# A decoder layer on eight cores: two first-norm rows per pass moved behind the mix, output projection started with the pool's chunks

## The chip, the cores and the metric

The kernel runs on all 8 cores of one Trainium2 chip, each core with its own prompt sequence and its own 16 sample sequences; the cores exchange nothing. The time is the device time of the slowest core in microseconds. Each core has TensorE (PE, matmuls into PSUM), VectorE (DVE), ScalarE (ACT), GpSimd (POOL) and SyncE (SP, which only issues DMAs here). Each engine works through its own list of instructions in order; engines meet through semaphores.

## The reference

One layer of a hybrid decoder, then a last norm. Cut to what matters:

```python
h = rmsnorm(x, norm1_g);  z = h @ w_in                   # zx, zg, zp, 512 each
xc = causal_dwconv(zx, 4 taps)
r, i = sigmoid(xc @ wa + ba), sigmoid(xc @ wx + bx)      # block diagonal heads
a = exp(-8 * r * softplus(-lam));  b = sqrt(1 - a*a) * (i * xc)
hl = scan(h_t = a_t * h_{t-1} + b_t)
lru_out = hl * gelu(zg)
pool_out = causal pooling of zp (windows 2, 4, 8, 16) @ wg * scale
x = x + concat([lru_out, pool_out]) @ w_out
u = causal_dwconv(rmsnorm(x, norm2_g) @ ffn_up, 3 taps)
x = x + (gelu(u_gate) * u_val) @ ffn_down
y = rmsnorm(x, final_g)
```

A core has 2048 prompt tokens and 128 sample tokens, model width 1024, hidden width 3072.

## The kernel before

The 2176 tokens of a core are 17 rows of 128 tokens (row j; row 3 holds the sample tokens). Everything up to the second norm runs in five passes (k = 0 to 4) over token segments of 384 + 128, 448, 448, 448 and 320 tokens. `N1_OF[k]` lists the rows whose first norm feeds segment k: (0..3), (4..7), (8, 9, 10), (11..14), (15, 16). `O_OF[k]` lists the rows whose output projection is complete with segment k: (0..3), (4, 5, 6), (7..10), (11, 12, 13), (14, 15, 16).

The order on each engine is written out by hand. Pass k holds the projection of segment k's input and the end of segment k-1's recurrence:

- TensorE: `w_in_mm(k, 0..3)` (L790, the zx chunks), then per row `zp_mm` (L813) and `band_mm` (L827 to L837, the pooling), then `gates_mm` (L801) and the zg chunks by `w_in_mm(k, 4..7)`, in pass 1 also `fold_mm` (L861, pool weights folded into `w_out`), then `w_out_mm(k-1, j)` (L874) for the three or four rows of `O_OF[k-1]`. A tile of it is 16 matmuls: two halves of 512 columns by eight chunks of 128, four of the LRU branch (H) and four of the pool (mixP).
- VectorE: the conv taps of segment k (`taps`, L1249, 12 instructions), the cast that feeds the gates (`cast`, L1278), `recurrence(k-1)` in two pairs of chunks (L1292, the scan L1310, the mix L1323, which writes the LRU chunks into H and counts `v_mix`), `f1(k)` (L1284), the second norm of one row left over (`n2_xn`, L1232), the first norm of the later rows of `N1_OF[k+1]` (`n1_xn`, L1217), then the additions `x1_add` (L1223, projection plus residual) and second norms of `O_OF[k-1]`. The first two rows of `N1_OF[k+1]` are normed earlier: rows 8 and 9 in pass 1 after the cast, rows 11, 12 and rows 15, 16 at the end of passes 1 and 2, so in front of the taps of passes 2 and 3.
- ScalarE (all by L979): identity copies that begin the taps (`conv_id`), copies out of PSUM, tanhs of the gates (which wait for the scan of the segment before), gelu of zg, exp, square root, and the squares of both norms. Changes of function need an ACT_TABLE_LOAD.
- POOL: the two small instructions of each norm's 1/rms (L596, L598), the squares of the decay (L651), the weight loads.
- SP: in order, for pass k: the transposes of the first two rows of `N1_OF[k+1]` (`turn_n1`, L492), the x loads of two rows of `N1_OF[k+2]` (`load_xa`, L472), the transpose of the left-over second norm (`turn_n2`, L487) and a residual load (`load_xb`, L478), the transposes of the later rows of `N1_OF[k+1]`, more x loads, then per projected row its spill to DRAM (L482), its transpose and a residual load. From row 8 on, the normed rows reach the transposed buffer H through these DMA transposes; `w_in_mm(k+1)` waits until all rows of its segment have landed.

PSUM is eight banks, given out in a fixed rotation; a matmul group waits until the former user of its bank has been read. `Eng.wait_ge` leaves out a wait that the engine has already passed. After the passes come the up projection with its three-tap conv (L890, L896, L1375), and the down projection (L958). The up projection over the last tokens waits for the transposes of the second norm of all 17 rows.

## Time and profile before

| | us |
|---|---|
| median of 3 runs | 771.13 (771.08 to 771.73) |
| the profiled execution | 769.0 |
| its span on the slowest core (core 7) | 767.4 |
| spans of the 8 cores | 763.2 to 767.4 |

| engine | busy us | share of the span |
|---|---|---|
| PE | 709.1 | 92% |
| DVE | 497.3 | 65% |
| ACT | 370.9 | 48% |
| POOL | 245.2 | 32% |

All rows are of core 7. Times count from the first instruction of the core. The passes are the first 215 us or so: pass 1 from about 55 us, pass 2 from 104, pass 3 from 140, pass 4 from 184. In a timeline row stand the start, the time drawn, the engine, line and operation, output and inputs with their shapes, how many instructions are merged, and in brackets how long the engine was idle before it and what released it. Shares of busy time are averages over stages with different limits, so the stages are read one by one.

### The profile page before, as it was taken

To read this page: it belongs to the slowest core of one execution; us is meant where nothing else is said; L and a number is where in the kernel's file an instruction comes from. 1 tells how busy PE (TensorE), PEld (TensorE's weight loads), DVE (VectorE), ACT (ScalarE), POOL (GpSimd) and SP (SyncE) were. 2 spreads that over 40 slices of the span, in tenths; PEclk is the share of its full clock that TensorE was granted. 3 is DMA by queue.
4 is the path that set the end of the run, shared out by engine and by line. 5 is a ranking of instruction groups with operands and counts; after the bars stand their busy time and mean duration, and the time that the engine had idled before them with its cause. 6 is when DMAs were issued, how large, how long until landed. Compare 5 with 4: busy or idle time off the path is not lost.

```text
span 767.4 us, 11377 instructions; the slowest of 8 cores (763.2 to 767.4 us)
## 1 busy us (share of the span) xinstructions
PE 709.1 (92%) x3720; PEld 354.4 (46%) x3720; DVE 497.3 (65%) x733; ACT 370.9 (48%) x605; POOL 245.2 (32%) x263
## 2 busy tenths in 40 slices
PE   1888898979699899999999999999999999999995
PEld 1343343435344455555555555555554444444442
DVE  2648679786898888878887878887884042222222
ACT  4499778775754555555545555555552011111011
POOL 5053123404144345525534434433435010000000
PEclk9999899999999999999999999999999999999998
DMA  9998385919995166236144134044038653233321
GB/s 202 179 298 148 107 182 145 226 27 156 230 243 153 50 83 83 27 58 82 18 67 56 11 45 56 4 53 56 2 56 165 125 184 113 87 111 111 109 83 55
DMA packets 77161, 81.41 MB, mean 106 GB/s; under 512 B 31247, under 2 KB 61583, under 8 KB 77086
## 3 DMA queue, kind: packets, MB, share of 16 engines
q0 software_dynamic: 35472, 24.55, 25.9%
q1 hardware_dynamic: 41630, 56.13, 25.4%
q8 instruction: 30, 0.49, 0.3%
q14 instruction: 29, 0.24, 0.1%
HBM read 79.30 MB, written 19.32 MB: 129 GB/s over the span
## 4 chain that ended last, share of the span: by engine, by line
PE 68%; DVE 10%; issue 8%; ACT 5%; DMA 5%; POOL 2%; DVEq 0%; SPq 0%; ACTq 0%; POOLq 0%
PE ps L896 33%; PE ps L958 20%; PE ps L890 9%; PE ps L874 4%; ACT sb_arena L979 4%; DMA sb_H<-ffn_down 3%; DVE sb_arena L1310 3%; DMA sb_xa<-xp 1%; DVE sb_arena L1375 1%; PE ps L790 1%; DVE sb_arena L1249 1%; DVE sb_arena L1217 1%; ACT L979 1%; DVE sb_arena L1292 1%; DVE sb_arena L1232 1%
## 5 line engine op out<-in xcount | busy, mean ns | idle before, releaser
L1375 DVE SCALAR_TENSOR_TENSOR sb_arena<-ps,sb_vecs,sb_arena 128x832 f32<-128x832 f32 (+4 forms) x384 | 284.7, 773 | 63.8 <-ACT sb_arena L979 53.6
L896 PE MATMUL ps<-sb_H,sb_xa 128*128 128x418 bf16 (+1 forms) x1536 | 274.6, 339 | 2.5 <-DMA sb_H<-sb_arena 2.5
L979 ACT ACTIVATE sb_arena<-ps,sb_vecs 128x512 f32<-128x512 f32 (+3 forms) x164 | 151.1, 924 | 158.3 <-PE ps L896 134.8
L896 PEld LDWEIGHTS ps<-sb_H,sb_xa 128*128 128x128 bf16 x1536 | 150.2, 98 | 125.2 <-issue 3.3
L979 ACT ACTIVATE sb_arena<-sb_arena 128x832 f32<-128x832 f32 (+5 forms) x126 | 102.8, 831 | 191.0 <-DVE sb_arena L1431 158.2
L641 POOL TENSOR_TENSOR sb_arena<-sb_arena 128x832 bf16<-128x832 f32 (+1 forms) x72 | 125.0, 1736 | 192.2 <-ACT sb_arena L979 152.7
L596 POOL TENSOR_SCALAR sb_stats<-sb_stats 128x1 f32<-128x1 f32 x51 | 17.3, 338 | 249.3 <-ACT sb_arena L979 249.0
L890 PE MATMUL ps<-sb_H,sb_xa 128*128 128x512 bf16 x384 | 86.6, 379 | 0.0
L1431 DVE TENSOR_TENSOR sb_arena<-ps,sb_arena 128x1024 f32<-128x1024 f32 x17 | 20.8, 1224 | 93.5 <-PE ps L958 93.5
L958 PE MATMUL ps<-sb_arena 128*128 128x512 bf16 x340 | 78.9, 379 | 0.0
L958 PE MATMUL ps<-sb_H,sb_arena 128*128 128x512 bf16 x340 | 78.0, 379 | 0.8 <-DMA sb_H<-ffn_down 0.8
L790 PE MATMUL ps<-sb_H,sb_arena 128*128 128x451 bf16 (+4 forms) x320 | 63.4, 353 | 5.5 <-ACT sb_arena L979 2.5
L979 ACT ACTIVATE sb_arena<-ps 128x32 f32<-128x32 f32 (+7 forms) x160 | 51.2, 338 | 14.3 <-PE ps L813 9.6
L890 PEld LDWEIGHTS ps<-sb_H,sb_xa 128*128 128x128 bf16 x384 | 37.6, 98 | 43.7
L958 PEld LDWEIGHTS ps<-sb_H,sb_arena 128*128 128x128 bf16 x340 | 33.2, 98 | 41.1 <-issue 1.2
L958 PEld LDWEIGHTS ps<-sb_arena 128*128 128x128 bf16 x340 | 33.3, 98 | 40.1
L1434 DVE SCALAR_TENSOR_TENSOR sb_arena<-sb_arena,sb_stats,sb_xa 128x1024 f32<-128x1024 f32 x17 | 21.8, 1284 | 42.7 <-POOL sb_stats L598 42.7
L790 PEld LDWEIGHTS ps<-sb_H,sb_arena 128*128 128x128 bf16 x320 | 31.0, 99 | 35.0 <-issue 9.9
L874 PE MATMUL ps<-sb_arena,sb_H 128*128 128x512 bf16 x136 | 37.5, 401 | 8.9 <-DVE sb_H L1323 6.4
L651 POOL TENSOR_TENSOR sb_arena<-sb_arena 128x448 f32<-128x448 f32 (+2 forms) x20 | 20.0, 1023 | 63.2 <-ACT sb_arena L979 63.2
L874 PE MATMUL ps<-sb_arena 128*128 128x512 bf16 x136 | 36.9, 396 | 0.0
L958 PE MATMUL ps<-sb_xa,sb_arena 128*128 128x512 bf16 x136 | 34.9, 379 | 0.0
(79 smaller groups left out, 504.1 us busy)
## 6 DMA issues: line engine op xcount, KB each, us to landing
sb_xa<-ffn_up POOLq DMA_DIRECT2D x24, 512.0 KB, 10.9
x1s<-sb_arena SPq DMA_DIRECT2D x17, 512.0 KB, 5.0
sb_arena<-x1s SPq DMA_DIRECT2D x17, 512.0 KB, 4.1
y<-sb_arena SPq DMA_DIRECT2D x17, 512.0 KB, 2.9
sb_xa<-xp SPq DMA_DIRECT2D x16, 512.0 KB, 7.4
sb_arena<-xp SPq DMA_DIRECT2D x16, 512.0 KB, 5.0
sb_arena<-ffn_down POOLq DMA_DIRECT2D x5, 512.0 KB, 14.3
sb_arena<-w_in POOLq DMA_DIRECT2D x2, 1024.0 KB, 24.9
```

The lines of the kernel that those rows point to most:

```text
L641: e.tensor_tensor(out=actT[:, pr, c0:c0 + L], in0=acc_u[u % NACC][:, 0, 0:L], in1=acc_u[u % NACC][:, 1, 0:L], op=ALU.mult).then_inc(s["p_g ...
L651: e.tensor_tensor(out=a2[c][:, 0:L], in0=tr[c][:, 0:L], in1=tr[c][:, 0:L], op=ALU.mult).then_inc(s["p_a2"], 1)
L790: ins = e.matmul(bk[:, 0:L + h], lhsT=w_in_bf[:, kc, m * 128:(m + 1) * 128], rhs=H[:, kc, col - h:col + L], start=(kc == 0), stop=(kc == 7))
L874: ins = e.matmul(bk[:, half * 512:half * 512 + 512], lhsT=at, rhs=w_out_bf[:, kc, half * 512:half * 512 + 512], start=(kc == 0), stop=(kc ...
L890: ins = e.matmul(bk, lhsT=wt[:, kc, :], rhs=H[:, kc, 0:512], start=(kc == 0), stop=(kc == 7))
L896: ins = e.matmul(bk[:, SLOT_AT + n0 * i:SLOT_AT + n0 * i + UP_N[i]], lhsT=wt[:, kc, :], rhs=H[:, kc, c0 + n0 * i:c0 + n0 * i + UP_N[i]], s ...
L958: ins = e.matmul(bk[:, half * 512:half * 512 + 512], lhsT=actT[:, c, j * 128:(j + 1) * 128], rhs=wd_of(c, half), start=(c == 0), stop=(c = ...
L979: return e.activation(out=out, in_=in_, func=func, **kw)
L1310: e.tensor_tensor_scan(out=a2[c][:, 0:L], data0=tr[c][:, 0:L], data1=ti[c][:, 0:L], initial=0.0 if k == 0 else oh[:, c, 0:1], op0=ALU.mult ...
L1375: e.scalar_tensor_tensor(out=o_, in0=i_, scalar=vcol(V_FCW, a * 48 + ch), in1=o_, op0=ALU.mult, op1=ALU.add).then_inc(s["v_ut"], 1)
L1431: e.tensor_tensor(out=xr[j % 3], in0=two_of(("down", j))[:, :], in1=xr[j % 3], op=ALU.add).then_inc(s["v_yadd"], 1)
L1434: e.scalar_tensor_tensor(out=yb[j % 2], in0=xr[j % 3], scalar=stat(2, j, 2), in1=gfr, op0=ALU.mult, op1=ALU.mult).then_inc(s["v_yst"], 1)
```

## The change

On VectorE, the first norms of the first two rows of `N1_OF[k+1]` in passes 1, 2 and 3 are placed behind `recurrence(k-1)`, that is behind the mix, and ahead of `f1(k)`. Before, rows 8 and 9 stood between the cast and the recurrence of pass 1, and rows 11, 12 and 15, 16 at the end of the pass before, in front of the taps. SP's list is the same; its transposes of these rows wait for the norms.

On TensorE, each tile of the output projection begins with the four pool chunks of both halves, which need no `v_mix`, and then takes the four LRU chunks one by one, each after a wait for its own mix and for both halves.

```diff
                     q.wait_ge(s["a_pout"], j + 1)
-                    q.wait_ge(s["v_mix"], 4 * k + 4)
                     for half in range(2):
-                        for kc in range(8):
-                            at = H[:, kc, col:col + 128] if kc < 4 else mixP[:, kc - 4, col:col + 128]
-                            ins = e.matmul(bk[:, half * 512:half * 512 + 512], lhsT=at, rhs=w_out_bf[:, kc, half * 512:half * 512 + 512],
-                                           start=(kc == 0), stop=(kc == 7))
+                        r = slice(half * 512, half * 512 + 512)
+                        for kc in range(4, 8):
+                            e.matmul(bk[:, r], lhsT=mixP[:, kc - 4, col:col + 128], rhs=w_out_bf[:, kc, r], start=(kc == 4), stop=False)
+                    for kc in range(4):
+                        q.wait_ge(s["v_mix"], 4 * k + kc + 1)
+                        for half in range(2):
+                            r = slice(half * 512, half * 512 + 512)
+                            ins = e.matmul(bk[:, r], lhsT=H[:, kc, col:col + 128], rhs=w_out_bf[:, kc, r], start=False, stop=(kc == 3))
                     ins.then_inc(s["pe_wout"], 1)
...
                         cast(k)
-                    if k == 1:
-                        n1_xn(n1[0])
-                        n1_xn(n1[1])
                     if k == 0:
...
                         recurrence(k - 1, (2, 3))
+                        for j in n1[:2]:
+                            n1_xn(j)
                         f1(k)
...
                             x1_add(o[3])
-                    if 0 < k and k + 2 < NSEG:
-                        for j in N1_OF[k + 2][:2]:
-                            n1_xn(j)
```

## Rows read from the trace of the kernel before

**Rows 1.** Waits of TensorE: who waited for whom, us in total, times, longest.

```profile
PE ps L874 <- DVE sb_H L1323: 6.4, 3, 2.8
PE ps L896 <- DMA sb_H<-sb_arena: 2.5, 1, 2.5
```

**Rows 2.** The chain that ended last, in order of time: start, us, what.

```profile
251.76 3.38 DMA sb_H<-sb_arena
...
255.63 17.08 PE ps L896 x96
```

**Rows 3.** Timeline of VectorE, pass 1.

```profile
69.31 2.48 DVE L1217 SCALAR_TENSOR_TENSOR sb_arena<-sb_xa,sb_stats,sb_arena 128x1024 bf16<-128x1024 f32 x2
...
94.24 1.23 DVE L1223 TENSOR_TENSOR sb_arena<-ps,sb_arena 128x1024 f32<-128x1024 f32 x1 [5.80 <-PE ps L874]
```

**Rows 4.** Timeline of ScalarE, pass 1: table load and tanhs of the gates.

```profile
74.81 1.28 ACT L979 ACT_TABLE_LOAD   x1 [1.10 <-DVE sb_arena L1310]
...
81.59 1.16 ACT L979 ACTIVATE sb_arena<-ps,sb_der 128x448 f32<-128x448 f32 x2 [0.58 <-DVE sb_arena L1310]
83.66 1.16 ACT L979 ACTIVATE sb_arena<-ps,sb_der 128x448 f32<-128x448 f32 x2 [0.92 <-DVE sb_arena L1310]
```

**Rows 5.** Timeline of TensorE: starts of the projections and of w_in in pass 3.

```profile
87.77 1.86 PE L874 MATMUL ps<-sb_arena,sb_H 128*128 128x512 bf16 x4 [2.21 <-ACT sb_arena L979]
...
128.90 1.02 PE L874 MATMUL ps<-sb_arena,sb_H 128*128 128x512 bf16 x4 [1.62 <-DVE sb_H L1323]
...
140.39 6.29 PE L790 MATMUL ps<-sb_H,sb_arena 128*128 128x451 bf16 x32 [0.98 <-DMA sb_H<-sb_arena]
...
168.07 1.51 PE L874 MATMUL ps<-sb_arena,sb_H 128*128 128x512 bf16 x4 [1.97 <-DVE sb_H L1323]
...
204.40 1.02 PE L874 MATMUL ps<-sb_arena,sb_H 128*128 128x512 bf16 x4 [2.80 <-DVE sb_H L1323]
```

**Rows 6.** Timeline of ScalarE, pass 2: the fourth identity copy.

```profile
110.78 0.73 ACT L979 ACTIVATE sb_arena<-ps,sb_vecs 128x448 f32<-128x448 f32 x1 [0.81 <-PE ps L790]
```

**Rows 7.** Timeline of VectorE: taps of pass 2, rows 13 and 14, taps of pass 3.

```profile
110.36 7.18 DVE L1249 SCALAR_TENSOR_TENSOR sb_arena<-ps,sb_vecs,sb_arena 128x448 f32<-128x448 f32 x12
...
132.00 3.83 DVE L1217 SCALAR_TENSOR_TENSOR sb_arena<-sb_xa,sb_stats,sb_arena 128x1024 bf16<-128x1024 f32 x2
...
149.19 7.18 DVE L1249 SCALAR_TENSOR_TENSOR sb_arena<-ps,sb_vecs,sb_arena 128x448 f32<-128x448 f32 x12
```

**Rows 8.** Timeline of SP's DMA issues in pass 2 (drawn time is the issue).

```profile
119.41 1.02 SPq L472 DMA_DIRECT2D sb_xa<-xp  x2
132.18 1.23 SPq L487 DMA_TRANSPOSE sb_H<-sb_arena  x1
...
134.36 3.64 SPq L492 DMA_TRANSPOSE sb_H<-sb_arena  x2
```

**Rows 9.** DMA queues from 134 to 141 us (share of 16 engines), then landing at L492.

```profile
q1 hardware_dynamic: 2919, 1.70, 100.7%
...
DMA to landing us min/median/max: 3.1/4.5/5.9
```

**Rows 10.** Table by stretch: us, busy of PE, PEld, DVE, ACT, POOL; PEclk, DMA.

```profile
88.00:94.00 6.00, 6.00 (x17) 2.13 (x16) 0.45 (x1) 3.53 (x5) 3.60 (x4) 0.55 0.70 210
...
168.00:172.40 4.40, 4.33 (x13) 1.68 (x14) 3.27 (x5) 4.37 (x7) 1.50 (x2) 0.61 0.00 0
```

**Rows 11.** Timeline of VectorE, passes 3 and 4: additions and start of the last recurrence.

```profile
173.48 1.23 DVE L1223 TENSOR_TENSOR sb_arena<-ps,sb_arena 128x1024 f32<-128x1024 f32 x1 [2.22 <-PE ps L874]
176.94 1.23 DVE L1223 TENSOR_TENSOR sb_arena<-ps,sb_arena 128x1024 f32<-128x1024 f32 x1 [2.23 <-PE ps L874]
...
186.45 1.23 DVE L1223 TENSOR_TENSOR sb_arena<-ps,sb_arena 128x1024 f32<-128x1024 f32 x1 [0.71 <-DMA sb_arena<-xp]
...
211.57 1.23 DVE L1223 TENSOR_TENSOR sb_arena<-ps,sb_arena 128x1024 f32<-128x1024 f32 x1 [2.23 <-PE ps L874]
...
213.90 0.89 DVE L1292 SCALAR_TENSOR_TENSOR sb_arena<-sb_arena 128x320 f32<-128x320 f32 x2
```

## The prediction, made before the change was run

> **What bounds the kernel now.** I read the views in this order: granted clock and waits of TensorE, the chain that ended last, then the timelines of the five passes (the loop over k), engine by engine. From 255.63 us TensorE runs almost without a gap to the end; what it waits for there is the transpose of the last normed row, issued at 251.76 us [rows 1, 2]. So the question is by how much the change brings that instant forward. Before it, in passes 1 to 4, no engine is full: VectorE's order decides, because the scans feed ScalarE's tanhs, these free the banks of TensorE, and TensorE's output projection (L874) waits for VectorE's mix (L1323): 6.4 us in three waits, 1.62, 1.97 and 2.80 us [rows 1, 5]. VectorE in turn waits for the projection at its x1 additions (L1223) [rows 3, 11]. The cycle has slack in one place and none in another, so each pass is worked out by itself. Shifts are against the same instant of the trace of before; s is what is accumulated.
>
> **Pass 1: two normed rows leave the place before the recurrence.** Two L1217 take 2.48 us as drawn [rows 3]; a follower starts just before their drawn end, so 2.4 is taken. ScalarE stands behind them three times: 1.10, 0.58 and 0.92 us for the scans [rows 4], together 2.60. With the scans 2.4 earlier these waits nearly vanish, the last folded chunk is written 2.4 earlier, and that is what the first projection waits for (2.21 us, ends at 87.77) [rows 5]. The mix was long done there, so pool-first gains nothing in this pass. The rows now stand behind the mix, where VectorE had 5.80 us idle before x1_add(0) at 94.24 [rows 3]; the first norm of row 10 may wait up to 1 us for row 8's transpose, covered too. Their transposes and two x loads move about 13 us later on SP's queue, still over 10 us before pass 2 needs them. Term: -2.4 (bounds -2.0 and -2.6).
>
> **Pass 2: rows 11 and 12 leave the place before the taps.** Twelve taps take 7.18 us from 110.36, 0.593 each [rows 7]. The fourth chunk's first tap needs the identity copy that ends at 110.78 + 0.73 = 111.51 [rows 6]; nine taps stand from it on, so the cast can begin at 116.9 instead of 117.5: only 0.55 of the 2.4 is gained, since the projection's pace takes over. The mix, 0.2 us ahead of the projection at 128.90 [rows 5], ends at 128.1 instead of 128.7. TensorE, free at 127.3 - 0.55 = 126.7, starts with eight pool matmuls (a tile of 16 is 3.46 us, the distance of the additions at 173.48 and 176.94 [rows 11], so 0.216 each and 1.7 together) and finds every chunk mixed: the three tiles end at 137.1 instead of 139.4, a gain of 2.3 us on TensorE.
>
> It is given back. Behind the mix now stand rows 11, 12 (2.4), then f1, the second norm of row 3, rows 13 and 14. These last two took 3.83 us together and ended at 135.8 [rows 7]; now 2.4 - 0.55 = 1.85 later, 137.7. All four transposes must land before w_in of pass 3 can start, which already waited 0.98 us for the last one and started at 140.39 [rows 5]. SP's queue is passed in order: transposes 11 and 12, x loads 15 and 16 (which stood at 119.41 in a quiet stretch), transpose of row 3, a residual load, transposes 13 and 14 [rows 8]. An SP issue of a transpose takes 1.23 to 1.83 us there; transpose 14 was issued at 134.36 + 1.9 = 136.3 and w_in started 4.1 later, with SP's transfers at 100.7% of the DMA engines in that stretch [rows 5, 8, 9]. Now its issue is at 138.4 and 2 transposes and 2 loads more stand in the same stretch. By the nearest rows landing takes 3.1 to 5.9 us [rows 9]: 141.5 to 144.3, and 142.9 is taken (near the loaded row, 4.5). So TensorE is idle for 5.8 us, from 137.1 to 142.9.
>
> **Clock.** Rows show stretches at the 1.2 GHz level after TensorE had idled for 2 us with shorter gaps before: 88 to 94 us at 0.55 and 168 to 172.4 at 0.61 [rows 10]. A matmul stretch of 6.0 us at 0.55 does the work of about 3.3, loss 2.7; 4.4 us at 0.61 loses 1.7. An idle of 5.8 us is longer than any of these, so I take a fall, at 2.2 us (bounds 0 and 3.4, the latter for a core whose fall lasts longer than these). The Trainium skill, "TensorE: Matmul & The Clock Gate", section "Why this matters for your kernels", names long idle gaps between bursts of matmuls as what sends TensorE back to half rate. It speaks against this change in pass 2; the trace's two falls agree with its direction, and no row here has a gap as long. Without a fall the total would be 2.2 us better (a rival below).
>
> **Pass 3.** w_in takes 6.2 us from its start [rows 5], the fourth identity copy 0.8 more [rows 6], nine taps 5.35: the cast can start at 142.9 + 2.2 + 12.3 = 157.4 instead of 149.19 + 7.11 = 156.3 [rows 7]. That the rows 15 and 16 no longer stand before the taps is used up by this. Shift +1.1 (bounds: earliest landing without a fall 141.5 + 12.3 = -2.5; latest with a long one 144.3 + 3.4 + 12.3 = +3.7). TensorE's work from the start of w_in to the projection took 168.07 - 1.97 - 140.39 = 25.7 us [rows 5] with some 2.5 of gaps for VectorE and ScalarE, so 23.1 at full pace; it ends at 142.9 + 2.2 + 23.1 = 168.2 and the mix at 167.8 + 1.1 = 168.9: the pool matmuls fill the difference and the wait of 1.97 [rows 5] is gone, as is the slow stretch at 168 to 172.4. But VectorE has rows 15 and 16 (2.4) behind this mix, where it had 2.22 us idle before x1_add(7): this addition comes 0.1 + s late. x1_add(8) follows at once, where it waited for 2.23 more [rows 11]. The second norm of row 7 then waits for ScalarE's square and POOL's rstd (some 2.4 us) : 174.8 + 2.4 = 177.2 against 176.94 + 1.1 = 178.1, so it comes 0.9 earlier; behind it on SP stand its transpose and the load for x1_add(10), which waited 0.71 for that load at 186.45 [rows 11] and which stands before the taps of pass 4. Term: -0.9 (bounds 0 and -1.5; 1.5 is about what the projection leads by).
>
> **Pass 4.** No moved row. TensorE waited 2.80 us for the mix [rows 5]; now pool chunks (1.73 us) and the first two mix chunks run in that wait, and the first tile ends 2.75 earlier. x1_add(11) can gain only the 1.06 that VectorE was idle; x1_add(12), at 211.57 after 2.23 idle [rows 11], comes 2.8 earlier; the second norm between it and the last recurrence waits for square and rstd, so the recurrence starts at 211.95 instead of 213.90 [rows 11]: -1.95 (bounds -1.1 and -2.8). From there to 251.76 the chain is VectorE, ScalarE and POOL; TensorE had 2.48 us of slack at the end [rows 1] and the transpose of row 10, which gates its first up tiles, is not earlier than s. So the slack falls to about 1.1 and does not run out.
>
> Other edits at nothing: the number of matmuls and weight loads is the same (136 by 136 per half); the order half within chunk is that of L896, which runs at full pace; three more waits per pass stand ahead of matmuls that have nothing behind them but the same tile.
>
> **Sum.** -2.4 + 1.1 - 0.9 - 1.95 = -4.15 us. The profiled execution is 769.0 us (span 767.4 and 1.6 around it), so 764.9; the median of the runs shown is 771.13, 2.1 above it, and the same shift gives 767.0.
>
> **Rivals.**
> 1. No fall of the clock in pass 3, or a prompt landing: -4.15 - 2.2 = -6.3, 764.8 us. For it: falls in the trace don't follow every gap (none after the 1.62 us at 128.90 [rows 5]). Against: the length of this one. Chance 0.2.
> 2. The norm rows only move the wait: landing at 144.3 with a long fall (+3.7), and pass 3's term 0: -2.4 + 3.7 - 1.95 = -0.65, 770.5 us. For it: w_in already waited for this very transpose, the engines at 100.7%. Chance 0.12.
> 3. Slower: the transposes of pass 2 queue behind the moved loads. It decides at a shift of +5.25 in pass 3, that is a landing at about 147.0 with a fall of 2.2: 8.6 us after issue against 5.9 at most in [rows 9]. At 11 us it is +7.7 there and +2.4 in all, 773.5 us. Chance 0.05.
> 4. Pass 1 brings nothing because ScalarE's pass waits for something else (a bank, a fold) in place of the scans: -1.8, 769.4 us. Against: the three waits name the scans. Chance 0.08.
> The forecast, with its spread of 1.5 us either way, has the other 0.55.
>
> **How the numbers follow.** Forecast 767.0. The range of 764.7 to 769.5 takes in the first and the fourth rival and the bounds of landing and clock around the sum; the second and third are outside. About 0.2% (1.5 us) is what a measurement of this kernel can tell from no change. Faster by more: forecast, rival 1 and most of rival 4, 0.84; within: rival 2 and the rest, 0.11; slower: 0.05.
>
> **What would show it.** Pass 1: first projection at 85.4. Pass 2: L874 starts near 124.3 (126.7 - 2.4), and the wait of w_in for the transposed rows grows from 1 to some 6 us, with the clock at half behind it; if it is under 3 us, the pass 2 step is wrong. Pass 3: no wait of L874 for the mix. Pass 4: x1_add(12) without its 2.2 us. At the end TensorE's wait for the last transpose is 1 us and the full-pace stretch starts at 251.5 instead of 255.63. If VectorE idles before its taps in pass 3 on the identity copies, the landing decides as said; if it doesn't, the forecast is too slow.

## The result, and the profile after

The changed kernel takes 772.82 us (median of 14 runs), the kernel before 770.66 beside it: ratio 1.0026 [1.0013, 1.0038]. It is 2 us slower. The forecast was 767.0 in a range of 764.7 to 769.5: the sign is wrong and the time lies outside the range. The profiled execution took 772.59 us (span 771.0 on core 7, the cores 761.6 to 771.0).

| | before | after |
|---|---|---|
| PE busy us | 709.1 | 714.1 |
| DVE busy us | 497.3 | 499.3 |
| w_in (L790 in both): mean ns of one | 353 | 376 |
| wait of w_in for the transposed rows, us | 0.98 | 7.39 |
| waits of the projection for the mix, us | 6.4 in 3 | none |

Waits of TensorE after, as in [rows 1] (who waited for whom, us in total, times, longest). No line of the projection on the mix (L1326 now) is left. In its place stands the first line below, larger than the three waits that it replaces.

```profile
PE ps L790 <- DMA sb_H<-sb_arena: 7.4, 1, 7.4
...
PE ps L899 <- DVE sb_arena L1394: 2.3, 1, 2.3
```

Timeline of TensorE after, which answers to [rows 5]: the projection of pass 2 starts at once and runs at full pace, then comes the hole, then w_in of pass 3 in 9.12 us where it took 6.29.

```profile
126.18 1.89 PE L873 MATMUL ps<-sb_arena 128*128 128x512 bf16 x8
...
134.82 1.89 PE L878 MATMUL ps<-sb_arena,sb_H 128*128 128x512 bf16 x8
144.10 9.12 PE L790 MATMUL ps<-sb_H,sb_arena 128*128 128x451 bf16 x32 [7.39 <-DMA sb_H<-sb_arena]
```

The table by stretch over the hole (columns as in [rows 10]): TensorE does nothing for 7 us and the granted clock falls to the 1.2 GHz level (0.51 of full) for the next 6.

```profile
137.00:144.00 7.00, 0.00 (x0) 0.00 (x0) 5.58 (x5) 4.36 (x8) 2.89 (x4) 0.69 1.22 283
144.00:150.00 6.00, 5.90 (x17) 2.40 (x18) 2.40 (x3) 4.00 (x8) 3.52 (x7) 0.51 0.92 223
150.00:153.00 3.00, 3.00 (x17) 1.55 (x16) 1.02 (x2) 1.45 (x2) 0.00 (x0) 1.00 0.96 172
```

The chain that ended last (start, us, what) runs through both losses: in pass 2 VectorE's norms (L1220 is the first norm, L1235 the second), then SP's queue, then a transpose in flight, then the slow w_in; in pass 3 a spill to DRAM and the load that waits for it.

```profile
129.28 1.28 DVE sb_arena L1220
130.56 2.14 DVE sb_arena L1287 x4
132.71 1.88 DVE sb_arena L1235
134.67 1.23 SPq L487
...
136.85 2.25 SPq L492
139.20 4.66 DMA sb_H<-sb_arena
...
144.10 9.13 PE ps L790 x32
...
180.22 5.55 DMA x1s<-sb_arena
185.83 5.49 DMA sb_arena<-xp
```

To compare kernels by stages, I read in the timelines of all 8 cores the starts of VectorE's scans: scan 0 is the first of pass 1, scan 4 of pass 2, and so on, scan 16 the first of the last recurrence; the end is the core's last instruction. Means of the 8 cores, us:

| kernel | scan 0 at | 0 to 4 | scan 4 to w_in(3) | w_in(3) to scan 8 | 8 to 12 | 12 to 16 | 16 to end |
|---|---|---|---|---|---|---|---|
| before | 74.0 | 45.2 | 20.6 | 18.3 | 35.8 | 19.6 | 551.8 |
| forecast for after | 71.6 | 44.6 | 23.7 | 16.9 | 34.9 | 17.7 | 551.8 |
| after | 72.5 | 44.3 | 25.45 | 16.9 | 37.0 | 17.9 | 552.5 |

(The row of the forecast is the row of before with the terms of the prediction added.) The time is that of the slowest core, some 3.7 us above the mean of the cores in both kernels. The mean of the spans of all 8 cores over a kernel's runs is steadier (to some 0.3 us) than the median of the slowest, so it is given too, as "core mean". Three kernels (e13, e14, e15) ran on a chip whose second die stood at a lower clock in all runs, so they have no ratio, and for them the mean of cores 0 to 3 is compared.

### The profile page after: what moved, and what is told of

It reads as the page before. It is cut to its first block, busy times and chain, and to the rows that moved or that the text cites. A ratio compares the mean times of both kernels' runs of the same rounds, so it can differ in the third digit from the quotient of the medians.

```text
span 771.0 us, 11392 instructions; the slowest of 8 cores (761.6 to 771.0 us)
## 1 busy us (share of the span) xinstructions
PE 714.1 (93%) x3720; PEld 357.7 (46%) x3720; DVE 499.3 (65%) x733; ACT 370.3 (48%) x605; POOL 248.4 (32%) x263
## 4 chain that ended last, share of the span: by engine, by line
PE 71%; DVE 10%; issue 7%; DMA 6%; ACT 3%; SPq 1%; POOL 0%; DVEq 0%; ACTq 0%; POOLq 0%
PE ps L899 33%; PE ps L961 23%; PE ps L893 9%; DMA sb_xa<-xp 4%; ACT sb_arena L982 3%; PE ps L790 2%; DVE sb_arena L1313 2%; DVE sb_arena L1374 1%; PE ps L813 1%; DVE sb_arena L1235 1%; PE ps L873 1%; PE ps L878 1%; DMA x1s<-sb_arena 1%; DMA sb_arena<-xp 1%; DVE sb_arena L1220 1%
## 5 line engine op out<-in xcount | busy, mean ns | idle before, releaser
L596 POOL TENSOR_SCALAR sb_stats<-sb_stats 128x1 f32<-128x1 f32 x51 | 16.8, 330 | 252.4 <-ACT sb_arena L982 251.9
L1430 DVE TENSOR_TENSOR sb_arena<-ps,sb_arena 128x1024 f32<-128x1024 f32 x17 | 20.8, 1224 | 92.6 <-PE ps L961 92.6
L790 PE MATMUL ps<-sb_H,sb_arena 128*128 128x451 bf16 (+4 forms) x320 | 69.1, 376 | 12.3 <-DMA sb_H<-sb_arena 7.4
L961 PE MATMUL ps<-sb_arena 128*128 128x512 bf16 x340 | 78.9, 379 | 0.0
L982 ACT ACTIVATE sb_arena<-ps 128x32 f32<-128x32 f32 (+7 forms) x160 | 51.4, 342 | 14.2 <-PE ps L813 10.1
L790 PEld LDWEIGHTS ps<-sb_H,sb_arena 128*128 128x128 bf16 x320 | 32.9, 104 | 45.4 <-issue 20.6
L961 PEld LDWEIGHTS ps<-sb_H,sb_arena 128*128 128x128 bf16 x340 | 33.3, 98 | 40.1
L651 POOL TENSOR_TENSOR sb_arena<-sb_arena 128x448 f32<-128x448 f32 (+2 forms) x20 | 24.2, 1235 | 59.1 <-ACT sb_arena L982 59.1
L1252 DVE SCALAR_TENSOR_TENSOR sb_arena<-ps,sb_vecs,sb_arena 128x448 f32<-128x448 f32 (+1 forms) x48 | 27.9, 644 | 13.7 <-ACT sb_arena L982 13.7
L961 PE MATMUL ps<-sb_xa,sb_arena 128*128 128x512 bf16 x136 | 34.9, 379 | 0.0
L813 PE MATMUL ps<-sb_arena,sb_H 128*128 128x512 bf16 x136 | 33.7, 400 | 1.0 <-DMA sb_arena<-w_in 0.8
```

The costliest lines, as they stand in the source:

```text
L651: e.tensor_tensor(out=a2[c][:, 0:L], in0=tr[c][:, 0:L], in1=tr[c][:, 0:L], op=ALU.mult).then_inc(s["p_a2"], 1)
L790: ins = e.matmul(bk[:, 0:L + h], lhsT=w_in_bf[:, kc, m * 128:(m + 1) * 128], rhs=H[:, kc, col - h:col + L], start=(kc == 0), stop=(kc == 7))
L813: ins = e.matmul(bk, lhsT=H[:, kc, col:col + 128], rhs=w_in_bf[:, kc, 1024:1536], start=(kc == 0), stop=(kc == 7))
L961: ins = e.matmul(bk[:, half * 512:half * 512 + 512], lhsT=actT[:, c, j * 128:(j + 1) * 128], rhs=wd_of(c, half), start=(c == 0), stop=(c = ...
L982: return e.activation(out=out, in_=in_, func=func, **kw)
L1252: e.scalar_tensor_tensor(out=o_, in0=i_, scalar=vcol(V_CW, j * 4 + c), in1=o_, op0=ALU.mult, op1=ALU.add).then_inc(s["v_tap"], 1)
```

## The experiments

Each kernel ran beside the kernel before on its chip, and ratio and core mean are against it (the core mean as a difference). Numbers in brackets behind a ratio are its 95% interval. Kernels from different chips are compared through their ratios, so such a comparison is uncertain by both intervals.

**The change again, and the kernel before again** (no edit), to see what repeats.

> The changed kernel once more, beside the others of its batch on the same chip. Both theories: 1 to 4 us slower than before (ratio 1.0013 to 1.005). Theory A (moved rows): TensorE waits 7 us ahead of w_in of pass 3 for the transposes, then runs at the lower clock, and x1_add(9) and x1_add(10) of pass 3 wait for their residual loads. Theory B (the new matmul order itself costs): L873 and L878 take longer per tile than the 3.46 us of before, or have idle between them.

> The kernel before once more, for its stages on every core in a second execution. Both theories: the stages from the first scan of one pass to that of the next as in the first profile (45.2, 38.8, 35.8 and 19.6 us, means of the cores) within 0.5 us; only the start may differ.

The change: 1.0026 [1.0011, 1.0042], core mean +1.3 us. Its stages repeat within 0.2 us but for the start (scan 0 at 73.3). Before: stages within 0.3 us of the first profile. So a stage can be read to some 0.3 us; the start of pass 1 can't (scan 0 stands anywhere from 71 to 79 us over the cores of all kernels, and within one kernel it differs by up to 6 us from core to core).

**The projection alone, and the moved norms alone.**

The edit of e1 is the first hunk of the change, of which these lines are the core; e2 is the changed kernel with that hunk turned round.

```diff
-                    q.wait_ge(s["v_mix"], 4 * k + 4)
...
+                    for kc in range(4):
+                        q.wait_ge(s["v_mix"], 4 * k + kc + 1)
```

> Only the new order and waits of the output projection; the norm rows stand where they stood before. Theory A: faster by 2 to 4 us (1.95 in pass 4, where the pool's chunks fill the 2.8 us wait for the mix, and up to 2.3 in pass 3, where x1_add(7) and x1_add(8) come earlier); nothing in pass 1, nothing in pass 2, since w_in of pass 3 waits for the transposes at the same instant (140.4). Ratio 0.995 to 0.9975. Theory B: slower than before, ratio 1.001 or more.

> Only the norm rows moved, old projection. Theory A: -2.4 in pass 1, then given back: w_in of pass 3 starts at the same late instant as in the changed kernel (its wait about 5 us instead of 7, as the projection starts 2 later), and pass 3's residual loads come late. 1 to 5 us slower than before, ratio 1.001 to 1.006, and slower than the changed kernel by about the 2 us of pass 4. Theory B: faster than before, ratio 0.997 or less.

Measured: e1 0.9995 [0.9982, 1.0007], core mean 0.0; e2 1.0049 [1.003, 1.0068], core mean +3.8. The moved norms are the loss. The new projection alone brings none of the 2 to 4 us that theory A gave it. It shortens the stage from scan 12 to 16 as forecast (19.6 to 17.7) and nothing in pass 3, where TensorE's lead isn't used: w_in of pass 4 starts 3.0 us earlier but the taps behind it don't, since VectorE first adds x1_add(10), and that waits for its load, also here. VectorE in pass 3 of e1 (core 4):

```profile
182.38 1.23 DVE L1226 TENSOR_TENSOR sb_arena<-ps,sb_arena 128x1024 f32<-128x1024 f32 x1 [1.35 <-DMA sb_arena<-xp]
...
189.94 1.23 DVE L1226 TENSOR_TENSOR sb_arena<-ps,sb_arena 128x1024 f32<-128x1024 f32 x1 [2.21 <-DMA sb_arena<-xp]
```

**Only rows 8 and 9 moved (pass 1), with the new projection.**

```diff
                         recurrence(k - 1, (2, 3))
-                        for j in n1[:2]:
-                            n1_xn(j)
+                        if k == 1:
+                            n1_xn(n1[0])
+                            n1_xn(n1[1])
...
+                    if 0 < k and k + 2 < NSEG:
+                        for j in N1_OF[k + 2][:2]:
+                            n1_xn(j)
```

> The new projection, and of the norm rows only rows 8 and 9 (pass 1) behind the mix; rows 11, 12, 15 and 16 back at the end of the pass before. Theory A: -2.4 of pass 1 and the gain of the projection alone, together 4.5 to 6.5 us faster than before, ratio 0.9915 to 0.994; w_in of pass 3 waits at most 3.5 us. Theory B: like the changed kernel within 2 us.

0.9964 [0.9952, 0.9977], core mean -2.6 us. That is less than the 0.9915 to 0.994 expected, by what e1 lacked. Against e1 the rows of pass 1 are worth 0.31% or 2.4 us (2.6 by the core mean). Two intervals of 0.13% either way stand behind this difference, so it is uncertain by more than 1 us; the stages, read further below, give 1.7. Against the whole change, the other four rows cost 0.62% or 4.8 us (3.9 by the core mean).

**Rows 11, 12 back, or rows 15, 16 back.**

This is e7 (rows 11, 12 back at the end of pass 1); e8 has `k != 3` and `k == 2` (rows 15, 16).

```diff
-                        for j in n1[:2]:
-                            n1_xn(j)
+                        if k != 2:
+                            for j in n1[:2]:
+                                n1_xn(j)
...
+                    if k == 1:
+                        for j in N1_OF[k + 2][:2]:
+                            n1_xn(j)
```

> The changed kernel, but rows 11 and 12 are normed in front of the taps of pass 2 as before; rows 8, 9, 15, 16 stay behind the mix. Theory A (rows 11 and 12 delay the transposes of rows 13 and 14): w_in of pass 3 starts 20.6 us after the first scan of pass 2 as before, the taps of pass 3 begin up to 3.5 us earlier, and 2 us of that are lost again in pass 3 at the residual loads: ratio 0.993 to 0.996. Theory E (rows 15 and 16 are what costs): slower than the version with rows 8 and 9 alone (0.9964), 0.998 or more.

> The changed kernel, but rows 15 and 16 are normed in front of the taps of pass 3 as before; rows 8, 9, 11, 12 stay behind the mix. Theory A: from the first scan of pass 2 to that of pass 3 it takes 42 us or more as in the changed kernel (38.8 before), as the transposes of rows 13 and 14 still come late; from there to pass 4 35.6 instead of 37.0. Ratio 1.000 to 1.003. Theory E: as the version with rows 8 and 9 alone, 0.995 to 0.9975.

| kernel | ratio | core mean | scan 4 to w_in(3) | 4 to 8 | 8 to 12 |
|---|---|---|---|---|---|
| e3, neither moved | 0.9964 | -2.6 | 20.6 | 38.8 | 35.6 |
| e7, rows 15, 16 moved | 0.998 [0.9956, 1.0004] | -2.4 | 20.8 | 36.7 | 37.3 |
| e8, rows 11, 12 moved | 0.9998 [0.9981, 1.0015] | -0.6 | 25.3 | 42.6 | 34.8 |
| e0, both moved | 1.0026 | +1.3 | 25.5 | 42.2 | 36.8 |

Rows 11 and 12 alone cost 0.34% (2.6 us, 2.0 by the core mean): they bring 1.3 us from scan 0 to 4 (45.9 in e3, 44.6 in e8) and lose 4.7 in the landing before w_in(3), of which the stages behind it win back a part. Rows 15 and 16 bring 2.1 us in front of the taps of pass 3 and give back 1.7 in the stage behind; but with rows 11 and 12 moved too, the taps of pass 3 wait for w_in(3) anyway (42.2 against 42.6), the 2.1 are gone and the 2.0 behind remain. The prediction had seen the first half of that. The ratio of e7 does not part the theories (0.993 to 0.996 by A, 0.998 or more by E, and its interval holds both), so the stages decide here.

**The loads behind the transposes on SP, pass 2.**

```diff
-                    for j in ahead[:2]:
-                        load_xa(j)
+                    if k != 2:
+                        for j in ahead[:2]:
+                            load_xa(j)
                     for j in left:
                         turn_n2(j)
-                        load_xb(j + 3)
+                        if k != 2:
+                            load_xb(j + 3)
                     for j in n1[2:]:
                         turn_n1(j)
+                    if k == 2:
+                        for j in left:
+                            load_xb(j + 3)
+                        for j in ahead[:2]:
+                            load_xa(j)
```

> The changed kernel, but in SP's list for pass 2 the two x loads (rows 15, 16) and the residual load of row 6 stand behind the transposes of rows 13 and 14 instead of ahead of them. In the changed kernel, w_in of pass 3 starts 25.5 us after the first scan of pass 2 (mean of the cores), against 20.6 before. Theory A (the loads share SP's queue and the DMA engines with the transposes): 23 to 24 us, and the kernel 1 to 2 us faster than the changed one, ratio to before 0.9995 to 1.002. Theory C (only VectorE's later norms of rows 13 and 14 count, the loads are hidden): 25.0 or more, ratio 1.002 or more.

1.0019 [1.0001, 1.0038], core mean +1.0. Scan 4 to w_in(3) falls from 25.5 to 23.7: the three loads, 1.5 MB in the same stretch, are 1.8 us of the landing. By the end of pass 3's stage most of it is lost again (4 to 8 41.8 instead of 42.2, 8 to 12 37.5 instead of 36.8), where the same loads now come later. So about 0.3 us is left of it in the whole (core mean), which the intervals don't tell from nothing.

**The clock kept up.** 28 extra matmuls of 512 columns in front of w_in(3), into the bank that w_in(3) then overwrites from its start, so the output is unchanged.

```diff
+                    if k == 3 and i == 0:
+                        for _ in range(28):
+                            e.matmul(bk[:, 0:512], lhsT=w_in_bf[:, 0, 0:128], rhs=w_in_bf[:, 1, 0:512], start=True, stop=True)
```

> The changed kernel with 28 matmuls of 512 columns (6.0 us at full pace) into the bank of w_in(3, 0) before its wait for the transposed rows; what they write is overwritten by the real group. Theory A (the idle drops the clock and that costs): w_in of pass 3 takes 6.3 us on every core instead of 7.6 to 9.1, and from its start to the next scan it stays near 16.9 minus the loss; 1.5 to 2.5 us faster than the changed kernel, ratio 0.9995 to 1.0007. Theory D (the lower clock is hidden by VectorE): like the changed kernel, 1.0015 to 1.004.

0.9999 [0.9978, 1.0021], core mean -1.0 us: 2.1 us better than the change by the ratios, whose intervals overlap a little, and 2.3 by the core mean. Core 7 of it, timeline and table by stretch:

```profile
135.93 6.21 PE L783 MATMUL ps<-sb_arena 128*128 128x512 bf16 x28
143.36 6.29 PE L793 MATMUL ps<-sb_H,sb_arena 128*128 128x451 bf16 x32 [1.22 <-DMA sb_H<-sb_arena]
```

```profile
137.00:144.00 7.00, 5.78 (x28) 2.55 (x27) 5.39 (x5) 4.98 (x8) 2.27 (x3) 1.00 1.19 275
144.00:150.00 6.00, 6.00 (x33) 3.05 (x32) 3.27 (x4) 4.92 (x10) 3.52 (x7) 1.00 0.94 229
```

w_in(3) starts as late as without (25.5 behind scan 4) but takes 6.29 us on this core instead of 9.12 (on 7 of the 8 cores; on core 0, where it still waited 3.32 us, 7.97), and the stage from it to scan 8 is 15.1 us instead of 16.8: the fall of the clock costs 1.7 us there. The Trainium skill, "TensorE: Matmul & The Clock Gate", section "Why this matters for your kernels", says that idle gaps bring the half rate; this pair agrees: on core 7 the granted clock is 0.51 behind the idle stretch, 1.00 behind the same stretch filled.

**Pass 3: which order holds x1_add(10)?** SP's issues in pass 3, first of the kernel before, then after (drawn time is the issue; L487 transposes a second norm, L478 loads a residual, L482 spills, L492 transposes a first norm):

```profile
171.34 1.22 SPq L487 DMA_TRANSPOSE sb_H<-sb_arena  x1
172.65 0.51 SPq L478 DMA_DIRECT2D sb_arena<-xp  x1
174.78 0.33 SPq L482 DMA_DIRECT2D x1s<-sb_arena  x1
179.43 1.23 SPq L487 DMA_TRANSPOSE sb_H<-sb_arena  x1
180.75 0.51 SPq L478 DMA_DIRECT2D sb_arena<-xp  x1
```

```profile
172.08 2.57 SPq L492 DMA_TRANSPOSE sb_H<-sb_arena  x2
177.29 2.23 SPq L487 DMA_TRANSPOSE sb_H<-sb_arena  x1
179.61 0.52 SPq L478 DMA_DIRECT2D sb_arena<-xp  x1
180.22 0.38 SPq L482 DMA_DIRECT2D x1s<-sb_arena  x1
182.35 1.35 SPq L487 DMA_TRANSPOSE sb_H<-sb_arena  x1
185.83 0.33 SPq L478 DMA_DIRECT2D sb_arena<-xp  x1
```

The load of row 10 goes into the buffer of row 7, so it waits for row 7's spill to land. Before, the spill went out at 174.78 and had landed when the load's turn came at 180.75; after, it goes out at 180.22, behind the transpose of row 6, and the load stands until 185.83. Three kernels tried other orders in pass 3. e12: n2_xn(6), its transpose and load ahead of rows 15 and 16, on VectorE and on SP. e13: SP's transposes of rows 15 and 16 behind the load of row 10. e16: the same behind the spill of row 7, as here:

```diff
-                    for j in n1[:2]:
+                    for j in (n1[:2] if k != 3 else ()):
                         turn_n1(j)
...
                         spill_x1(j)
+                        if k == 3 and j == o[0]:
+                            for i in n1[:2]:
+                                turn_n1(i)
```

> The changed kernel, but in pass 3 the second norm of row 6 stands ahead of the first norms of rows 15 and 16, on VectorE and on SP's list, so that the residual load of row 9, the spill of row 7 and the load of row 10 are issued earlier; the number of instructions behind the mix is the same. Theory A (pass 3 loses at the chain of residual loads): from the first scan of pass 3 to that of pass 4 34.8 to 35.8 us instead of 37.0, and 1 to 2 us faster than the changed kernel, ratio to before 0.9995 to 1.002. Theory F (VectorE's two more instructions ahead of the additions are the loss themselves): 36.8 or more.

> The changed kernel with the same order on every engine, and only SP's list for pass 3 altered: the transposes of rows 15 and 16 stand behind the spill of row 7, its transpose and the residual load of row 10. Theory A2 (pass 3's loss is the place of these two transposes in SP's queue and on the DMA engines, ahead of the spill that gates the load of row 10): from the first scan of pass 3 to that of pass 4 35.0 to 36.0 us, as without the moved rows, instead of 36.9. Theory F (the two norms on VectorE ahead of x1_add(7) are the loss): 36.7 or more. Whole kernel: ratio 1.000 to 1.0015 by A2, 1.002 to 1.0035 by F.

> The changed kernel with one order on SP altered, in pass 3: the transposes of rows 15 and 16 are issued behind the transpose of row 6, the load of row 9 and the spill of row 7, instead of ahead of all of them. VectorE's order is that of the changed kernel. Theory S (SP's order is pass 3's loss: the spill of row 7 and with it the load of row 10 stand behind two transposes): the load of row 10 is issued 1.5 to 2 us earlier, the stage from the first scan of pass 3 to that of pass 4 falls from 37.0 to 35 to 36 us, ratio to the kernel before 1.0005. Theory V (the two norms on VectorE are the loss): the stage stays at 36.5 to 37.5, ratio 1.002 to 1.003. If the w_in of pass 4 starts more than 4 us later than in the changed kernel, the transposes of rows 15 and 16 have become the wait and the stage tells nothing.

e12: 1.0024 [1.0007, 1.0042], 8 to 12 37.2 us, no gain. By this figure alone theory F holds, but SP's list (core 4, scan 8 at 160.2) shows another reason: the transposes of 15 and 16, now between, take SP from 174.59 to 178.95 and the spill goes out at 179.05.

```profile
174.59 4.36 SPq L492 DMA_TRANSPOSE sb_H<-sb_arena  x2
179.05 1.38 SPq L482 DMA_DIRECT2D x1s<-sb_arena  x1
```

e13: 774.6 us against 766.0 in the mean of cores 0 to 3, 8 to 12 44 us: the two transposes come so late that w_in(4) waits for them, and the stage tells nothing of the question. e16: 1.0086 [1.0052, 1.012], the same overshoot (w_in(4) 26.8 us behind scan 8 instead of 21.5), so its stage tells nothing either; but its list on SP does (core 4, whose scan 8 is at 162.0, core 7 of the change 161.8):

```profile
177.51 2.00 SPq L487 DMA_TRANSPOSE sb_H<-sb_arena  x1
179.60 0.53 SPq L478 DMA_DIRECT2D sb_arena<-xp  x1
180.21 0.38 SPq L482 DMA_DIRECT2D x1s<-sb_arena  x1
```

With nothing ahead of them the three are issued when they were (177.29, 179.61, 180.22). So in the changed kernel it is not SP's two transposes that hold the spill, they are through at 174.65; SP then waits for n2_xn(6), which VectorE begins at 175.26 behind the two moved norms. In e12's order the transposes hold it. Either way it goes out at 179 to 180. The loss enters at both loads. In the mean of the cores x1_add(9) starts 19.8 us behind scan 8 in e8 (rows 15 and 16 not moved) and 22.1 in the change, x1_add(10) 26.2 and 28.3. e12 takes the delay out of x1_add(9) (21.0, without a wait on any core), yet x1_add(10) stays at 28.5 and waits for its load on 7 of 8 cores. No run moves the rows behind the mix and frees both loads, so how much of the 2 us is the loads and how much VectorE's longer list is not shown.

**The rows in VectorE's gaps.** If the place is the fault and not the moving, the norms should go where VectorE waits anyway: row 11 behind x1_add(0), row 12 behind n2_xn(1), row 15 behind n2_xn(4), row 16 behind x1_add(6); rows 8 and 9 and the projection as in the change. ScalarE's squares and POOL's rstd of these rows move up with them.

(`ah` is `N1_OF[k + 2][:2]`.)

```diff
                         x1_add(o[0])
+                        if k == 1:
+                            n1_xn(ah[0])
                         x1_add(o[1])
                         n2_xn(o[0])
+                        if k == 2:
+                            n1_xn(ah[0])
...
                         x1_add(o[2])
+                        if k == 2:
+                            n1_xn(ah[1])
                         n2_xn(o[1])
+                        if k == 1:
+                            n1_xn(ah[1])
```

e10 has besides the later rows of `N1_OF[k + 1]` (13 and 14 in pass 2) ahead of `f1` and of the left-over second norm, on VectorE and on SP.

> The version with rows 8 and 9 alone behind the mix, and rows 11, 12, 15, 16 no longer in front of the taps but in the gaps in which VectorE waits for the projection or for POOL (rows 11 and 12 around the additions of pass 1, rows 15 and 16 around those of pass 2); their squares on ScalarE and 1/rms on POOL are moved ahead accordingly. Theory A (what costs in the changed kernel is the place right behind the mix, not the leaving of the place before the taps): faster than the version with rows 8 and 9 alone by 1 to 4 us, ratio 0.9915 to 0.9955; from the first scan of pass 2 to that of pass 3 35.3 to 37 us instead of 38.8. Theory G (the taps are bound by w_in anyway): 0.9955 to 0.998.

> As the version before, and in pass 2 the norms of rows 13 and 14 stand right behind the mix, ahead of f1 and of the left-over second norm, with their transposes ahead of the one of row 3. Theory A: w_in of pass 3 waits under 1 us for the transposes instead of 2.7 and starts about 19 us after the first scan of pass 2 instead of 20.6; 1 to 2.5 us faster than the version with the rows in the gaps, ratio 0.989 to 0.994. Theory G: no difference between the two.

> The kernel with the rows in VectorE's gaps and the new order in the projection, again: ratio 0.993 to 0.994, beside the next one, which differs from it in the projection alone.

e9: 0.9934 [0.9912, 0.9956], 765.8 us, core mean -5.5; on another chip again (e17) 0.9948 [0.9928, 0.9967], 766.4 us, core mean -4.5, a little short of the 0.993 to 0.994 expected. It beats both kernels. Scan 4 to w_in(3) is 20.8 (before 20.6), 4 to 8 36.8 (before 38.8), 8 to 12 35.2. The gains in front of the taps are there once the landing isn't late: on core 5 of e9 w_in(3) waits 2.55 us, not 7.39.

```profile
142.15 7.97 PE L796 MATMUL ps<-sb_H,sb_arena 128*128 128x451 bf16 x32 [2.55 <-DMA sb_H<-sb_arena]
```

e10: 0.9957 [0.9939, 0.9975], slower than e9 against its expectation: w_in(3) comes 3.0 us earlier, and 1.6 us are lost from scan 0 to 4 and 2.7 from w_in(3) to scan 8. Why is not settled.

**What the projection is worth.**

> The new projection alone once more. By the stages of its first profile it is 1.6 us shorter from the first scan of pass 1 on, and its clocks are lower; its time was the same as before within 1 us. Theory H (the gain is 1.6 us and the first comparison fell at the edge of its interval): ratio 0.9975 to 0.9990, and the first scan at 74 us as before. Theory I (the gain is lost at the start or on the slowest core): 0.9993 to 1.0005.

> The fastest version so far (rows 8 and 9 behind the mix, rows 11, 12, 15, 16 in VectorE's gaps) with the old order of the projection. Theory H (the new projection is worth 1.6 us wherever it stands): slower than with the new one (0.9934) by about 1.6 us, 0.9945 to 0.9965, the stage from pass 4's first scan to the last recurrence 19.6 us instead of 17.8. Theory I: 0.9925 to 0.994.

> The same with the old order in the projection. By the stages so far (19.6 to 20.2 us instead of 17.8 before the last recurrence) it is 1.8 to 1.9 us behind: ratio 0.9955 to 0.9965. If the projection is worth nothing once the rows stand in the gaps, it is 0.993 to 0.994 as well.

(e14 is e1's program; e15 and e18 are e9 with the old loop of the projection.) e14 and e15, mean of cores 0 to 3: 764.2 and 761.2 us against 766.0, each with a standard error under 0.5. e18: 0.995 [0.9928, 0.9972], core mean -4.1, between its two expectations.

| pair (new against old projection) | ratio, difference | core mean | 12 to 16 | mean granted clock |
|---|---|---|---|---|
| e0, e2 (change) | -0.23% | -2.5 | 17.7, 20.4 | 0.983, 0.986 |
| e1, before | -0.05% | 0.0 | 17.7, 19.6 | 0.985, 0.991 |
| e17, e18 (gaps) | -0.02% | -0.4 | 17.7, 20.2 | 0.989, 0.992 |

The stage gains 1.9 to 2.7 us in every pair. The whole time shows it in e0 against e2, and in e14 against before (1.8 us less on cores 0 to 3), but not in e1, the same program as e14, and hardly in e17. In each pair of the table the mean granted clock is lower with the new order, and the traces show one place of that. The projection of pass 2 now ends earlier while the transposes land as before, so TensorE waits 2.2 to 3.6 us ahead of w_in(3) in e1, e3, e9 and e17, and w_in(3) then takes 7.6 us or more on 17 of their 32 cores. With the old order (before, e11, e18) the wait is 0.7 to 1.8 us and w_in(3) takes 6.3 on all 24. Core 1 of e18, then of e17, where the granted clock from 141 to 145 us is 0.63:

```profile
140.09 6.29 PE L796 MATMUL ps<-sb_H,sb_arena 128*128 128x451 bf16 x32 [1.04 <-DMA sb_H<-sb_arena]
```

```profile
140.89 7.77 PE L796 MATMUL ps<-sb_H,sb_arena 128*128 128x451 bf16 x32 [2.62 <-DMA sb_H<-sb_arena]
```

The stage from w_in(3) to scan 8 is 0.8 us longer in e17 than in e18 (16.35, 15.54). In e1 it is no longer than before (18.0); there rows 15 and 16 are still normed ahead of the taps. So a part of the gain is given back where the rows stand in the gaps; that the clock takes the rest is a guess, and no run isolates it.

## Why the prediction was wrong, step by step

It said -4.15 us; the profiled executions say +1.3 in the mean of the cores (765.2 to 766.5), the runs +2.0. Against the forecast the stages miss by +0.9 (start, which moves by itself), -0.3 (0 to 4), +1.75 (landing), 0 (w_in(3) to scan 8), +2.1 (8 to 12), +0.2 (12 to 16) and +0.7 (rest).

- **Pass 1, -2.4, and the taps of pass 2, -0.55: right in their sum, not in their parts.** The cast of pass 1 stands ahead of every moved row, so I count from it, as its own start moves from execution to execution (68.6 us before, 69.3 after). From it to scan 4, mean of the cores, it is 50.6 us before, 50.6 in e1, 49.0 in e3, 47.6 in e8 and 47.4 in the change. Together that is -3.2, forecast -2.95. But rows 8 and 9 alone bring 1.7, not 2.4: with rows 11 and 12 still ahead of the taps, VectorE's own list ends the pass, and its x1_add(3) waits 1.3 us for a load instead of 0.4. Taking rows 11 and 12 away then brings 1.4 (e3 to e8), not 0.55. In the change the taps follow w_in of pass 2, and this starts 3.2 us earlier behind the cast: the first projection starts 1.7 us earlier (the forecast had 2.4), and from its start to that w_in it takes 14.2 us instead of 15.7. That second part is luck. At full pace it is 13.8; on 7 of 8 cores of before a stretch at half clock (0.55 from 88 to 94 us in [rows 10]) made it longer, on 2 of 8 after. e1 has one such core, but e14, the same program, has three among its cores 0 to 3, so it changes from execution to execution.
- **Pass 2, landing of transpose 14 at "142.9": the first step that failed, by its size.** The mechanism (rows 11 and 12 put the later norms back, TensorE idles, the clock falls) is the one seen, but w_in(3) came 4.85 us later behind scan 4 (mean), not 3.05. On core 7, behind scan 4 (118.8), the norms of 13 and 14 ended at 19.4 us instead of 18.55, the last issue was at 20.4 instead of 19.25 and the start at 25.3 instead of 23.75. So 0.85 are norms, 0.3 SP's issue, 0.4 the landing (4.66 us and 0.24 until the start). The norms: the second norm of row 3 took 1.96 us instead of 1.28 [rows 7 gave the pair behind it as 3.83], because it now runs beside POOL's squares, which last 7.85 us instead of 5.67 (before, it was nearly done when they began at 131.84). I had priced a moved step at its old duration. That the loads would cost something was seen, at the middle of the landings; e5 puts it at 1.8 us.
- **Clock, 2.2: right in kind, 0.5 too much** (e6: 1.7 in the stage). The stage from w_in(3) to scan 8 came as forecast, 16.9, in part by luck: without the fall it is 15.1 (e6) and not 14.7, and the two errors cancel.

Timelines of VectorE and POOL before, pass 2 (the second norm of row 3, the squares) and pass 3 (the squares with one short overlap):

```profile
130.81 1.28 DVE L1232 SCALAR_TENSOR_TENSOR sb_arena<-sb_arena,sb_stats 128x1024 bf16<-128x1024 f32 x1
```

```profile
131.84 5.67 POOL L651 TENSOR_TENSOR sb_arena<-sb_arena 128x448 f32<-128x448 f32 x4 [8.80 <-ACT sb_arena L979]
...
170.90 3.82 POOL L651 TENSOR_TENSOR sb_arena<-sb_arena 128x448 f32<-128x448 f32 x4 [20.83 <-ACT sb_arena L979]
```

Timeline of VectorE after, pass 2, and of POOL beside it:

```profile
128.09 2.48 DVE L1220 SCALAR_TENSOR_TENSOR sb_arena<-sb_xa,sb_stats,sb_arena 128x1024 bf16<-128x1024 f32 x2
130.48 2.23 DVE L1287 SCALAR_TENSOR_TENSOR sb_arena<-sb_arena 128x448 f32<-128x448 f32 x4
132.62 1.96 DVE L1235 SCALAR_TENSOR_TENSOR sb_arena<-sb_arena,sb_stats 128x1024 bf16<-128x1024 f32 x1
134.50 3.82 DVE L1220 SCALAR_TENSOR_TENSOR sb_arena<-sb_xa,sb_stats,sb_arena 128x1024 bf16<-128x1024 f32 x2
```

```profile
131.27 7.85 POOL L651 TENSOR_TENSOR sb_arena<-sb_arena 128x448 f32<-128x448 f32 x4 [9.15 <-ACT sb_arena L982]
```

- **Pass 3, -0.9: the second step that failed, in sign.** Scan 8 to 12 is +1.2. The text said that x1_add(8) and the second norm of row 7 come earlier and that "behind it on SP stand its transpose and the load for x1_add(10)". Two waits on that path were left out: the load of row 9, which x1_add(9) now waits for, and the landing of spill 7 ahead of the load of row 10. Both hang on n2_xn(6), which the moved norms push back, from 11.4 to 13.5 us behind scan 8, and which itself took 1.95 us instead of 1.28. The second norm of row 7 did come earlier, though by 0.3 us and not 0.9 (180.99 on core 7, where 178.08 before and the shift of scan 8 give 181.3), and it gained nothing. The bounds of the term (0 and -1.5) excluded a loss with no reason given. VectorE in pass 3 after; the last line answers to 186.45 of [rows 11]:

```profile
175.26 1.95 DVE L1235 SCALAR_TENSOR_TENSOR sb_arena<-sb_arena,sb_stats 128x1024 bf16<-128x1024 f32 x1
177.14 2.34 DVE L1226 TENSOR_TENSOR sb_arena<-ps,sb_arena 128x1024 f32<-128x1024 f32 x2
...
184.62 1.22 DVE L1226 TENSOR_TENSOR sb_arena<-ps,sb_arena 128x1024 f32<-128x1024 f32 x1 [2.34 <-DMA sb_arena<-xp]
...
191.49 1.23 DVE L1226 TENSOR_TENSOR sb_arena<-ps,sb_arena 128x1024 f32<-128x1024 f32 x1 [1.51 <-DMA sb_arena<-xp]
```

- **Pass 4, -1.95: right in its stage** (-1.7 here, -1.9 to -2.7 in the pairs), less sure in the whole time (table above). x1_add(12) still waits 1.20 us, not 0.
- **The rest, 0:** +0.7 in these profiles. TensorE's last wait is 2.27 us, not 1, and it is for VectorE (L1394, in the first rows shown after), no longer for the last transpose as in [rows 1]; full pace begins at 258.46 on core 7, 2.8 us later than before and not 4.1 earlier. Why this last stage is longer stays open.
- **The rivals.** Rival 2 (the norm rows only move the wait) names what happened, with a worse pass 3 than it allowed. Rival 3 wanted a landing of 8.6 us; it was 4.66. The slower side was reached without it, by the sum of two losses of nearly 2 us each, a case the rivals did not hold.

## What to carry over

When work is moved behind a point, list what then stands behind it on the same engine and follow each item to its last consumer, through every buffer: a residual load that waits for a spill to land is a chain of two DMAs (5.55 and 5.49 us here), and on core 7 a norm that came 2 us late ended there as an addition 1.8 us late. A moved step must be priced beside the work it will then overlap, and a gain in front of a stage counts only if the stage isn't already held by something else. The better place for the norms was the idle time of their own engine, in front of the transfers that need them (e9, 0.9934), and not the first place behind the critical step.

## What the runs showed of the hardware

- A second norm of 128x1024 took 1.28 us alone and 1.95 us beside POOL's squares, and four squares of 128x448 took 3.82 us with one short overlap, 5.67 beside two norms and 7.85 beside three. The Trainium skill, "GPSIMD Engine Reference", section "Specifications", has the two engines share their SBUF interfaces; these rows agree.
- Two transposes of 128x1024 bf16 from SBUF to SBUF held SP's queue for 2.57 us (172.08, core 7 after) to 4.95 us (136.85) at issue alone, and whatever stood behind them waited.
- 28 useless matmuls in a hole of 7 us made the kernel 2.1 us faster by the ratios (2.3 by the core mean); on core 7 the granted clock behind the hole was 1.00 instead of 0.51.
- Behind a wait of 2.2 to 3.6 us w_in(3) took 6.29 us on 15 of 32 cores and 7.6 us or more on 17; behind waits of 0.7 to 1.8 us it took 6.29 on all 24.
- The slowest core was 3.2 to 4.2 us above the mean of the cores in nearly every kernel.
